# A delta rule's triangular solve whose 16x16 diagonal blocks are inverted on VectorE, one block to a partition

## What was changed

The 16x16 blocks on the diagonal of all 8 triangles, 64 in all, are stored to DRAM by eight transfers and loaded back so that each block lies in one partition. VectorE inverts them there by joining sizes 1, 2, 4 and 8. The inverses are stored to DRAM in one transfer and put into place in `Y2` by eight more. ScalarE issues all 18 transfers of a head. Levels 1 to 3 and the transposes of level 0 are gone from TensorE, ScalarE, VectorE and GpSimd; levels 4 to 6 stand in slots 18 to 23 as before. The projection parts keep their slots.

```diff
+BLOCK = 16
+BLOCKS = P // BLOCK
+FIRST_LEVEL = 4
...
-LEVEL_SLOT = 12
-CHUNK_SLOT = LEVEL_SLOT + 2 * (LEVELS - 1)
+SOLVE_SLOT = 12
+LEVEL_SLOT = SOLVE_SLOT + 6
+CHUNK_SLOT = LEVEL_SLOT + 2 * (LEVELS - FIRST_LEVEL)
...
+        SOLVES = TB * BLOCKS
+        low_blocks, inverse = X[0:SOLVES, HALF:HALF + BLOCK * BLOCK], X[0:SOLVES, T - BLOCK * BLOCK:T]
+        terms, joined = C1[0:SOLVES, HALF:T], C0[0:SOLVES, HALF:HALF + 64]
+        blocks_out = nc.dram_tensor("blocks_out", (BLOCKS, TB, BLOCK, BLOCK), F32, kind="Internal").ap()
+        blocks_in = nc.dram_tensor("blocks_in", (BLOCKS, TB, BLOCK, BLOCK), F32, kind="Internal").ap()
...
-            if t == 11:
-                pe.wait_ge(delta_vec, step(h, D_DVE, "at"))
-                pe.wait_ge(delta_act, step(h, D_ACT, "eg"))
-                pe.wait_ge(delta_pool, step(h, D_POOL, "C0"))
-                for i in (0, 1):
-                    turn(i, dbank[i], C0)
             level, part = level_at(t)
             if part == 0:
-                pe.wait_ge(delta_vec, step(h, D_DVE, f"Y{level - 1}" if level > 1 else "y1"))
+                if level == FIRST_LEVEL:
+                    pe.wait_ge(delta_vec, step(h, D_DVE, "at"))
+                    pe.wait_ge(delta_act, step(h, D_ACT, "eg"))
+                    pe.wait_ge(inverse_back, 16 * BLOCKS * (h + 1))
+                else:
+                    pe.wait_ge(delta_vec, step(h, D_DVE, f"Y{level - 1}"))
                 pe.wait_ge(delta_pool, step(h, D_POOL, f"C{level}"))
-                if level > 1:
+                if level > FIRST_LEVEL:
                     pe.wait_ge(delta_act, step(h, D_ACT, f"K{level - 1}"))
                 y = Ys[(level - 1) % 2]
...
+        def cells(tile, first, *dims):
+            return bass.AP(tensor=tile.tensor, offset=tile.offset + first,
+                           ap=[[tile.ap[0][0], SOLVES]] + [list(d) for d in dims])
+        def join_blocks(v, h, size):
+            nb, diagonal = BLOCK // (2 * size), 2 * size * (BLOCK + 1)
+            low, last = size * BLOCK, size * (BLOCK + 1)
+            products = cells(terms, 0, (size, nb * size * size), (1, size))
+            def multiply(x, x_first, x_block, x_row, y, y_first, y_middle, y_inner):
+                if nb > size:
+                    for a in range(size):
+                        made = v.tensor_tensor(
+                            cells(terms, size ** 2 * a, (size ** 3, nb), (size, size), (1, size)),
+                            cells(x, x_first + x_row * a, (x_block, nb), (0, size), (1, size)),
+                            cells(y, y_first, (diagonal, nb), (y_middle, size), (y_inner, size)), ALU.mult)
+                else:
+                    for b in range(nb):
+                        made = v.tensor_tensor(
+                            cells(terms, size ** 3 * b, (size ** 2, size), (size, size), (1, size)),
+                            cells(x, x_first + x_block * b, (x_row, size), (0, size), (1, size)),
+                            cells(y, y_first + diagonal * b, (0, size), (y_middle, size), (y_inner, size)), ALU.mult)
+                made.then_inc(delta_vec, 1)
+            v.wait_ge(delta_vec, step(h, D_DVE, "pairs" if size == SIZES[0] else f"bs{size // 2}"))
+            multiply(inverse, 0, diagonal, BLOCK, low_blocks, low, BLOCK, 1)
+            v.wait_ge(delta_vec, step(h, D_DVE, f"am{size}"))
+            v.tensor_reduce(cells(joined, 0, (1, nb * size * size)), products, mybir.AxisListType.X,
+                            ALU.add).then_inc(delta_vec, 1)
+            v.wait_ge(delta_vec, step(h, D_DVE, f"as{size}"))
+            multiply(joined, 0, size ** 2, size, inverse, last, 1, BLOCK)
+            v.wait_ge(delta_vec, step(h, D_DVE, f"bm{size}"))
+            v.tensor_reduce(cells(inverse, size, (diagonal, nb), (BLOCK, size), (1, size)),
+                            cells(terms, 0, (size ** 3, nb), (size ** 2, size), (size, size), (1, size)),
+                            mybir.AxisListType.X, ALU.add, negate=True).then_inc(delta_vec, 1)
+        def act_blocks(act, h, t):
+            if t == SOLVE_SLOT - 3:
+                act.wait_ge(delta_vec, step(h, D_DVE, "L1"))
+                for m in range(BLOCKS):
+                    rows_ = slice(BLOCK * m, BLOCK * (m + 1))
+                    act.dma_start(blocks_out[m].rearrange("n a i -> a n i"),
+                                  dec[rows_, :].rearrange("a (n c) -> a n c", n=TB)[:, :, rows_]).then_inc(triangle_out, 16)
+            if t == SOLVE_SLOT - 1:
+                act.wait_ge(triangle_out, 16 * BLOCKS * (h + 1))
+                act.dma_start(low_blocks, blocks_out.rearrange("m n a i -> (m n) (a i)")).then_inc(triangle_back, 16)
+            if t == SOLVE_SLOT + 3:
+                act.wait_ge(delta_vec, step(h, D_DVE, f"bs{SIZES[-1]}"))
+                act.dma_start(blocks_in.rearrange("m n a i -> (m n) (a i)"), inverse).then_inc(inverse_out, 16)
+            if t == SOLVE_SLOT + 4:
+                act.wait_ge(inverse_out, 16 * (h + 1))
+                act.wait_ge(delta_pool, step(h, D_POOL, "zeros"))
+                for m in range(BLOCKS):
+                    place = Ys[(FIRST_LEVEL - 1) % 2].rearrange("p (r n b i) -> p r b n i", r=2, n=TB, i=BLOCK)
+                    act.dma_start(place[BLOCK * m:BLOCK * (m + 1), m % 2, m // 2],
+                                  blocks_in[m].rearrange("n a i -> a n i")).then_inc(inverse_back, 16)
...
-            if t == 11:
-                for i in (0, 1):
-                    v.wait_ge(delta_products, step(h, D_PE, f"y{i}"))
-                    v.tensor_tensor(Y.rearrange("p (r n b s) -> p n b r s", r=2, n=TB, s=2)[:, 4 * i:4 * i + 4],
-                                    identf[:, :].rearrange("p (b r s) -> p b r s", r=2, s=2).unsqueeze(1)
-                                    .to_broadcast([P, TB // 2, P // 4, 2, 2]),
-                                    dbank[i].rearrange("p (n b r s) -> p n b r s", n=TB // 2, r=2, s=2),
-                                    ALU.subtract).then_inc(delta_vec, 1)
+            if t == SOLVE_SLOT:
+                v.wait_ge(triangle_back, 16 * (h + 1))
+                v.wait_ge(delta_pool, step(h, D_POOL, "ones"))
+                v.tensor_scalar(cells(inverse, 1, (2 * BLOCK + 2, BLOCK // 2)),
+                                cells(low_blocks, BLOCK, (2 * BLOCK + 2, BLOCK // 2)), -1.0, None,
+                                ALU.mult).then_inc(delta_vec, 1)
+            for size, slot in zip(SIZES, (SOLVE_SLOT, SOLVE_SLOT + 1, SOLVE_SLOT + 2)):
+                if t == slot:
+                    join_blocks(v, h, size)
...
-            slot = [8, 8, 11] + [LEVEL_SLOT + 2 * n - 5 for n in range(3, LEVELS)]
-            for level in [n for n in range(LEVELS) if slot[n] == t]:
-                if level == 0:
+            if t == 4:
+                pool.wait_ge(delta_products, step(h, D_PE, "gk1"))
+                pool.memset(Ys[(FIRST_LEVEL - 1) % 2], 0.0).then_inc(delta_pool, 1)
+                pool.memset(inverse, 0.0).then_inc(delta_pool, 1)
+                pool.wait_ge(delta_pool, step(h, D_POOL, "blank"))
+                pool.memset(inverse[:, 0:BLOCK * BLOCK:BLOCK + 1], 1.0).then_inc(delta_pool, 1)
+            for level, slot in zip(range(FIRST_LEVEL, LEVELS), (8, 8, LEVEL_SLOT + 1)):
+                if t != slot:
+                    continue
+                if level == FIRST_LEVEL:
                     pool.wait_ge(delta_vec, step(h, D_DVE, "L1"))
-                elif level == 2:
-                    pool.wait_ge(delta_products, step(h, D_PE, "y1"))
-                elif level > 2:
+                elif level == FIRST_LEVEL + 2:
                     pool.wait_ge(delta_products, step(h, D_PE, f"P{level - 2}"))
-                if level == 0:
-                    pool.tensor_tensor(C0.rearrange("p (n c) -> p n c", n=TB), dec.rearrange("p (n c) -> p n c", n=TB),
-                                       level_mask[:, 0, :].unsqueeze(1).to_broadcast([P, TB, P]),
-                                       ALU.mult).then_inc(delta_pool, 1)
-                else:
-                    nb = P >> (level + 1)
-                    mask = (level_mask[:, level, :].rearrange("p (b r s) -> p b r s", b=nb, r=2)[:, :, 0, :]
-                            .unsqueeze(1).to_broadcast([P, TB, nb, 1 << level]))
-                    pool.tensor_tensor(Cs[level % 2][:, 0:T // 2].rearrange("p (n b s) -> p n b s", n=TB, b=nb),
-                                       dec.rearrange("p (n b r s) -> p n b r s", n=TB, b=nb, r=2)[:, :, :, 0, :],
-                                       mask, ALU.mult).then_inc(delta_pool, 1)
+                nb = P >> (level + 1)
+                mask = (level_mask[:, level - FIRST_LEVEL, :].rearrange("p (b r s) -> p b r s", b=nb, r=2)[:, :, 0, :]
+                        .unsqueeze(1).to_broadcast([P, TB, nb, 1 << level]))
+                pool.tensor_tensor(Cs[level % 2][:, 0:T // 2].rearrange("p (n b s) -> p n b s", n=TB, b=nb),
```

(27 more changed lines are left out.)

## The computation

```python
decay = jnp.where(lower, jnp.exp(jnp.where(lower, diff, 0.0)), 0.0)
L = jnp.where(strict, jnp.einsum('bhncd,bhnsd->bhncs', k_beta, k) * decay, 0.0)
rhs = jnp.concatenate([v_beta, k_beta * jnp.exp(g)[..., None]], axis=-1)
sol = lax.linalg.triangular_solve(L, rhs, left_side=True, lower=True, unit_diagonal=True)
```

## Where the time went without the edit

| what | value |
|---|---|
| time, median of 3 runs | 921.59 us (920.72 to 982.87) |
| profiled execution, span of the slowest core (core 5) | 918.4 us |
| TensorE busy (weight loads beside it) | 883.2 us, 96% (741.2 us, 81%) |
| VectorE busy | 518.4 us, 56% |
| ScalarE busy | 396.7 us, 43% |
| GpSimd busy | 310.2 us, 34% |
| mean granted clock of TensorE by core | 0.992 to 0.997 |
| starts of the 512-column projection matmuls in a run of them, 184.07 to 185.94 us | 8 intervals in 1.87 us, 0.234 us each |

### One profiled run, no edit

One profiled execution on the slowest core, in us unless ns is written; L12 is line 12 of the kernel. 1 busy time (PEld: TensorE's weight loads), 2 busy tenths in 40 slices (PEclk: granted clock), 3 DMA queues, 4 the chain that ended last, 5 costly groups with the idle time before them and its releaser, 6 DMA issues. The chain is left out here.

```text
span 918.4 us, 15619 instructions; the slowest of 8 cores (915.4 to 918.4 us)
## 1 busy us (share of the span) xinstructions
PE 883.2 (96%) x6160; PEld 741.2 (81%) x6160; DVE 518.4 (56%) x1070; ACT 396.7 (43%) x935; POOL 310.2 (34%) x250
## 2 busy tenths in 40 slices
PE   5899999999999999999999999999999999999997
PEld 3567878887888788788878887887878889999996
DVE  5373576358446725763583467258533422398886
ACT  6236442735274354527442743554273411233323
POOL 3743433145143314331450433143303000055553
PEclk9999999999999999999999999999998999999999
DMA  8303002000211200020002102000204828789993
GB/s 248 124 23 116 24 24 92 24 24 24 92 34 37 89 27 25 24 92 24 25 24 92 46 25 92 24 24 1 70 1 144 273 92 278 272 278 325 317 323 111
DMA packets 21848, 91.91 MB, mean 100 GB/s; under 512 B 3088, under 2 KB 4368, under 8 KB 16016
## 3 DMA queue, kind: packets, MB, share of 16 engines
q1 hardware_dynamic: 21776, 90.92, 29.8%
HBM read 90.38 MB, written 0.52 MB: 99 GB/s over the span
## 5 line engine op out<-in xcount | busy, mean ns | idle before, releaser
L305 PE MATMUL psum<-n_hi,w_hi 128*128 128x512 f32 x512 | 232.1, 453 | 14.4 <-DVE n_lo L1171 10.2
L305 PE MATMUL psum<-n_hi,w_lo 128*128 128x512 f32 x512 | 203.5, 397 | 0.0
L305 PE MATMUL psum<-n_lo,w_hi 128*128 128x512 f32 x512 | 203.4, 397 | 0.0
L305 PEld LDWEIGHTS psum<-n_hi,w_hi 128*128 128x128 f32 x512 | 97.9, 191 | 29.7 <-issue 15.4
L305 PEld LDWEIGHTS psum<-n_hi,w_lo 128*128 128x128 f32 x512 | 96.8, 189 | 23.7
L305 PEld LDWEIGHTS psum<-n_lo,w_hi 128*128 128x128 f32 x512 | 98.0, 191 | 12.6 <-issue 2.6
L250 POOL TENSOR_TENSOR w_lo<-w_raw,w_hi 128x1024 fp32r<-128x1024 f32 x31 | 78.7, 2539 | 81.5 <-ACT w_hi L244 81.5
L558 ACT ACTIVATE R<-psum 64x256 f32<-64x256 f32 x96 | 36.3, 378 | 134.5 <-PE psum L519 133.8
L270 PE MATMUL psum<-n_own,wo 128*128 128x130 f32 (+1 forms) x640 | 82.2, 277 | 1.9 <-DMA wo<-w_own 1.9
L1379 PEld LDWEIGHTS psum<-scratch,ring 128*128 128x128 f32 x704 | 81.8, 190 | 2.0 <-issue 0.5
L1379 PE MATMUL psum<-scratch,ring 128*128 128x130 f32 x704 | 82.2, 275 | 0.3 <-DVE scratch L1525 0.3
(11 more groups left out here) (254 smaller groups left out, 1565.6 us busy)
## 6 DMA issues: line engine op xcount, KB each, us to landing
ring<-w_tail SPq DMA_DIRECT2D x45, 1024.0 KB, 6.8
wo<-w_own SPq DMA_DIRECT2D x40, 512.0 KB, 6.0
w_raw<-w_frame SPq DMA_DIRECT2D x32, 512.0 KB, 3.4
scratch<-x_t SPq DMA_DIRECT2D x16, 256.0 KB, 8.6
x_own<-x_t SPq DMA_DIRECT2D x1, 520.0 KB, 12.4
nfw<-norm_f SPq DMA_DIRECT2D x1, 512.0 KB, 3.2
out<-scratch SPq DMA_DIRECT2D x2, 256.0 KB, 2.2
taps<-ffn_conv SPq DMA_DIRECT2D x1, 66.0 KB, 3.4
```

The lines of the kernel that those rows point to most:

```text
L305: mm = pe.matmul(gemm_bank[half], w[U % 2][:, k, :], a[:, k, halves(half)], start=(k == 0 and j == 0), stop=(k == KB - 1 and j == 2))
```

## A guess before measuring

TensorE was taken to set the pace. Per head, 7.2 us removed less 5.2 wait less 2.4 clock loses 0.4, 3 us over seven heads; the last keeps about 2: 922 us, range 885 to 950.

## Measured

The kernel now needs 3.6% more time.

The changed kernel takes 956.84 us (median of 5 runs) where the one before takes 921.77 us: ratio 1.036, 95% interval 1.033 to 1.039. It is slower by 3.6%. The profiled execution takes 955.1 us on its slowest core, 36.7 us more than before.

What follows compares the result with a forecast made beforehand.

Steps and rivals of the forecast that it cites:

- Work removed: TensorE's queue, each head: three levels at 2.1 us and eight transposes at about 0.9 leave, 7.2 us, 57 in all.
- Other work in front of level 4: TensorE between the finished triangles and level 4: without the removed work it comes to level 4 after 12.6 us.
- The chain: Triangles to placed inverses: transfers 8.8 plus 4.0 us, VectorE 5.0, 17.8 in all; TensorE waits about 5.2 a head.
- The two groups of eight transfers: Block stores out and inverse transfers back: 2.2 us landing each, plus 2.0 us allowed for each group's eight issues.
- The clock: Around TensorE's wait in each head: granted clock 0.57 over 5.37 us of work, about 2.4 us lost.
- Sum of a head: Each of seven heads: 7.2 less 5.2 less 2.4, 0.4 us lost, 3 us in all.
- The last head: Final head: TensorE already waits and slows there, so it keeps about 2 us of gain.
- The transfers are small beside an idle DMA system: The chain's DRAM transfers: claimed small against a DMA system otherwise idle; no size given.
- TensorE asks nothing of ScalarE and VectorE before level 4: During TensorE's waits: ScalarE and VectorE stand too, but TensorE needs nothing from them before level 4; no cost given.
- The slower way named in the prediction: Eight small-piece transfers take 2.5 us more each direction: 5 us more a head, 957 us; slower by over 2%, 0.27.
- The faster way: Chain takes 14 us, the clock may stay up: about 880 us; faster by over 2%, 0.33.

## Afterwards

### Why the prediction was wrong

It said 922 us, no change, in a range of 885 to 950. Measured were 956.8 us. The mechanism was right in the main: work leaves TensorE, a chain through DRAM comes, TensorE waits for it and its clock falls. The step that failed is the length of the chain. The main cause of the measured outcome is that chain: 21.9 us from the finished triangles to the placed inverses in each of the first seven heads, where TensorE has only 12.6 us of other work. It waits 9.3 us a head to save 7.3 us of work, and loses another 1.7 to the clock. With each group of eight transfers made one, of the same bytes in the same pieces, the chain fell to 15.3 us and the kernel went from 1.036 to 0.974 of the time before, each beside the kernel before on its own chip. (That kernel moves the first 16 columns of each chunk in place of the blocks on the diagonal, so it prices the transfers and doesn't make the right inverse.)

- Work removed, 7.2 us a head: right, 7.3 by the profile (level 4 followed the triangles by 19.84 us before, and TensorE now comes to it after 12.56). With one transfer for eight, the wait at 2.5 us and the clock up, heads followed each other at 79.0 us, which is 83.8, the distance before, less 7.3 plus 2.5.
- Other work in front of level 4, 12.6 us: right. TensorE came there 12.56 us after the triangles.
- The chain, forecast 17.8 us, took 21.9: the step that failed, by 4.1 us. The two groups of eight transfers were put at 4.2 us each, 2.2 for the landing and a guess of 2.0 for the rest; they took 5.4 and 6.1 in the mean of seven heads. ScalarE needs 0.46 us for one issue, so the eighth starts 3.2 us after the first (eight fill 3.7 us of its queue), and its landing, 1.6 us on the way out and 2.2 us on the way back in the median, comes on top. VectorE took 6.0 us and not 5.0: its 13 small steps took 2.8 us, 0.2 each as forecast, but the four of 512 elements 3.2 and not 2.4. The load and the store were forecast at 2.2 each and took 2.4 and 2.0.
- The clock, forecast 2.4 us a head (5.37 us of work at a share of 0.57 give 2.3): right in kind, too large. It cost 1.7 us a head by the time from head to head, 1.8 by the time from level 4 to level 5. In one such wait, of 8.1 us, six of the ten slow microseconds lay in the wait itself, where they cost nothing. With one transfer for eight, and waits of 2.5 to 3.7 us, the clock fell behind half of the waits, and a fall cost 1.3 to 2.8 us.
- Sum of a head: 0.4 us lost was forecast, 3.6 were measured from head to head (87.4 after 83.8): 9.2 of wait, the mean of the second to the seventh head, less 7.3 plus 1.7. The difference from the forecast is 4.0 us of chain in these heads less 0.7 of clock and 0.1 of removed work. Against the forecast the first seven heads are some 20 us of the miss, the last head 11, and 4.7 were lost behind level 4 of the last head, where nothing was forecast.
- The last head, forecast to gain 2 us: wrong in direction. It lost 9.2 us up to level 4, and its chain took 28.4 us. The eight stores up to the load took 7.5 us and not 5.4, the load 3.9 and not 2.4, and the store of the inverses, 2.0 us elsewhere, 5.6, beside the weight loads of the closing stage, which kept the DMA share at 0.75 from 728 to 735 us. That these loads are the cause is not shown by an experiment; but with one transfer for eight the same store took 6.1 us in the last head, at a DMA share of 0.87 (675 to 681 us). "The transfers are small beside an idle DMA system" holds in the main for seven heads, not for this one.
- "TensorE asks nothing of ScalarE and VectorE before level 4": true, but at level 4 it does. When TensorE no longer waited for the inverses and read zeros in their place, it stood 4.0 us a head for a copy that ScalarE had behind its transfers, and the kernel took 1.0015 of the time before. When these were moved away too, it stood for VectorE: heads followed at 78.8 us instead of 76.5, and the cores whose clock stayed up took about 35 us less than in the kernel before, where 58 had been expected. In the changed kernel itself this cost nothing, as the wait for the chain was longer.
- The slower way named in the prediction, eight small-piece transfers that take 2.5 us more in each direction and a time of 957 us, gave the right time in part by luck: the groups of eight were longer by 1.2 and 1.9 us, and the last head and what came behind it gave much of the rest. The groups were long by their number of issues and not by their small pieces: 1024 pieces of 64 bytes in one store landed in 2.2 us, 128 in 1.6. The faster way, a chain of 14 us, was not reached.

The Trainium skill, "DMA: Bandwidth & Descriptors", section "Anatomy of one DMA — SWDGE (gpsimd) path", gives a transfer issued by GpSimd a fixed time of about 2.0 us, most of it the wait for the receipt of the last write. The transfers here are issued by ScalarE, and their time is near it: the 64 KB store of the inverses took 1.94 to 1.96 us from issue to landing in seven heads of eight. How this time is divided no run here shows.

The Trainium skill, "TensorE: Matmul & The Clock Gate", section "HAM oscillation — how this bites in real kernels", tells of a kernel whose matmuls stand for DMA in every turn of a loop, and whose clock is put down anew in each. The trace agrees: the granted clock fell to 0.50 in the wait of 8.13 us, stayed there through the next 4 us of work, and fell in each head; with the wait filled by 7.9 us of useless matmuls it stayed at 1.00 there in the first seven heads.

### What to carry to other kernels

When work leaves the engine that sets the pace, the latency of what replaces it has to fit into the other work between the producer and the consumer: measure that stretch first (here 12.6 us), then count every issue, landing and dependent step of the chain against it. A transfer split into eight costs seven more issues in series on its queue, 3.2 us here, and twice in the chain; the number of transfers is the first thing to bring down. An engine that waits in its queue for a chain holds up everything behind it, so look at what the pacing engine needs next from each engine that waits.

### What was not expected of the hardware

- One issue of a transfer of 128 pieces on ScalarE's queue takes 0.45 us (0.31 the shortest); one of 1024 pieces takes 0.36 us. The price is by transfer, not by piece.
- In one execution the clock fell behind 28 of 56 waits of TensorE of 2.5 to 3.7 us, behind one of 2.50 us and not behind one of 3.29 us. A fall cost 1.3 to 2.8 us: level 5 followed level 4 by 6.2 to 7.7 us against 4.9.
- The changed kernel with 72 more 128x512 matmuls, in its waits, took 1.013 of the time of the kernel before, the one without them 1.036.
- A 64 KB store, 1.95 us in seven heads, took 5.6 us in the eighth, beside loads that moved 300 GB/s.
